# Unread TensorE products ahead of the waits of a transformer block's second half, 8 cores

**Trace summary.** One profiled execution on the slowest core, in us unless ns is written; L12 is line 12 of the kernel. 1 busy time (PEld: TensorE's weight loads), 2 busy tenths in 40 slices (PEclk: granted clock), 3 DMA queues, 4 the chain that ended last, 5 costly groups with the idle time before them and its releaser, 6 DMA issues. The chain is left out here.

```text
span 1390.2 us, 17421 instructions; the slowest of 8 cores (1373.6 to 1390.2 us)
## 1 busy us (share of the span) xinstructions
PE 1273.5 (92%) x6432; PEld 1054.3 (76%) x6432; DVE 957.9 (69%) x1397; ACT 567.6 (41%) x867; POOL 258.3 (19%) x360
## 2 busy tenths in 40 slices
PE   3797999999999999999999999999699888886996
PEld 1276788878888888888888887987587767785885
DVE  1798888778888788796565668877513335546884
ACT  3274222222222222323554544646512345546673
POOL 3344434334333443300000100000111001000000
PEclk9899999999999999999999999999899999876998
DMA  9833666666676676655897755863300000327791
GB/s 272 244 107 113 204 213 198 208 215 199 208 229 199 207 242 191 205 183 179 265 296 233 229 177 164 256 181 123 125 1 1 16 1 1 121 91 272 260 344 46
DMA packets 93716, 243.98 MB, mean 175 GB/s; under 512 B 11456, under 2 KB 25152, under 8 KB 90688
## 3 DMA queue, kind: packets, MB, share of 16 engines
q1 hardware_dynamic: 85888, 219.79, 49.6%
q0 software_dynamic: 7744, 23.08, 5.3%
HBM read 204.81 MB, written 38.01 MB: 175 GB/s over the span
## 5 line engine op out<-in xcount | busy, mean ns | idle before, releaser
L61 PE MATMUL bank<-b_hi,s_hi 128*128 128x512 f32 x620 | 245.8, 396 | 9.7 <-DVE s_lo L715 9.1
L62 PE MATMUL bank<-b_lo,s_hi 128*128 128x512 f32 x620 | 243.0, 392 | 0.0
L63 PE MATMUL bank<-b_hi,s_lo 128*128 128x512 f32 x620 | 242.2, 391 | 0.0
L61 PEld LDWEIGHTS bank<-b_hi,s_hi 128*128 128x128 f32 x620 | 117.4, 189 | 37.8 <-DVE s_lo L715 10.4
L63 PEld LDWEIGHTS bank<-b_hi,s_lo 128*128 128x128 f32 x620 | 117.1, 189 | 24.8
L62 PEld LDWEIGHTS bank<-b_lo,s_hi 128*128 128x128 f32 x620 | 117.4, 189 | 23.5 <-issue 1.1
L61 PE MATMUL bank<-yu_hi,yw_hi 128*128 128x512 f32 x308 | 120.6, 392 | 3.5 <-DVE yu_lo L1237 2.0
L356 DVE CUSTOM_DVE_ANT_0 ada_w<-ada_w,cond_context 128x1024 f32<-128x1024 f32 x80 | 98.3, 1229 | 33.8 <-DMA ada_w<-in_w_ada 33.5
L62 PE MATMUL bank<-yu_lo,yw_hi 128*128 128x512 f32 x308 | 119.9, 389 | 0.0
L63 PE MATMUL bank<-yu_hi,yw_lo 128*128 128x512 f32 x308 | 119.9, 389 | 0.0
L61 PE MATMUL bank<-bc_hi,s_hi 128*128 128x256 f32 x352 | 101.6, 289 | 11.7 <-DVE v L977 11.2
(11 more groups left out here) (358 smaller groups left out, 2946.3 us busy)
## 6 DMA issues: line engine op xcount, KB each, us to landing
ada_w<-in_w_ada SPq DMA_DIRECT2D x80, 512.0 KB, 4.3
w_raw<-in_f_in SPq DMA_DIRECT2D x44, 512.0 KB, 6.2
g_raw<-in_f_in SPq DMA_DIRECT2D x11, 2048.0 KB, 13.5
yu_raw<-u_op SPq DMA_DIRECT2D x77, 256.0 KB, 4.0
w2s<-in_f_out POOLq DMA_DIRECT2D x88, 128.0 KB, 3.5
w_s<-w2s POOLq DMA_DIRECT2D x44, 256.0 KB, 4.5
u_op<-v SPq DMA_DIRECT2D x44, 256.0 KB, 4.6
yw_raw<-w_s SPq DMA_DIRECT2D x44, 256.0 KB, 3.1
```

The source lines that it names most:

```text
L61: pe.matmul(acc, w[0], x[0], start=start, stop=False)
L62: pe.matmul(acc, w[0], x[1], start=False, stop=False)
L63: return pe.matmul(acc, w[1], x[0], start=False, stop=stop)
```

**Old kernel.**

| | us |
|---|---|
| time, median of 3 executions | 1431.22 |
| lowest, highest of them | 1387.01, 1528.27 |
| the profiled execution's own time | 1392.12 |
| its span (slowest core, core 2) | 1390.2 |
| spans of the 8 cores | 1373.6 to 1390.2 |
| mean granted TensorE clock of the cores | 0.955 to 0.963 of full |

**Computes.**

```python
a_lat = modulate(rmsnorm(h_lat, norm_pre[l, 1]), m_lat[3], m_lat[4])
a_ctx = modulate(rmsnorm(h_ctx, norm_pre[l, 1]), m_ctx[3], m_ctx[4])
# token_mixing: q, k, v and the gates from a @ w_in, then
mla_lat = blocked_attend(q_l, k_all, v_all)       # softmax(q k^T) v over 1280 tokens
gla_lat = gla_output(gla_bidirectional(...), lg)  # gated linear attention, both directions
y_lat = concatenate([mla_lat, gla_lat]) @ w_out
h_lat = h_lat + m_lat[5] * rmsnorm(y_lat, norm_post[l, 1])
h_lat = ffn_sublayer(h_lat, norm_pre[l, 2], norm_post[l, 2], ..., ffn2_w_in[l], ffn2_w_out[l])
```

**Patch.** A helper issues n float32 products of constants (the array of ones by the first 256 columns of the rope table) into a bank; each starts and stops its own sum, and nobody reads it. It is called at seven steps of `STEPS` with a table `BUSY` (step: bank claimed, n), ahead of the scores of head 2 and of the transposes of heads 1 to 7, ahead of the output projection, ahead of the transposes behind it, and ahead of the last group's transposes: 82 products in all. The bank is in most places one that a later step would claim next. The wait for the rope table moves from step `zo` to ahead of the list.

```diff
--- before.py
+++ after.py
@@ -1746,6 +1746,13 @@
 
 
         def second_tensor(pe):
+            def busy(acc, n):
+
+                for _ in range(n):
+                    pe.matmul(acc[:, 0:CTX], ones[:, :], rope[:, 0:CTX], start=True, stop=True)
+
+            BUSY = {("gT", 0): (("gv", 0), 14), ("zo", 0): (("gv", 0), 4), ("z", 3): (("gv", 4), 5), ("lv", 7): (("gv", 7), 6), ("kvs", 0): (("gv", 8), 3), ("z", 8): (("gv", 9), 2), ("kvs", 2): (("gv", 9), 3)}
+
             def h(i):
                 acc = claim(pe, ("h", i))
                 pe.wait_ge(u_s, U_ADDS + 27 + i)
@@ -1925,6 +1932,8 @@
 
             def s(h):
                 acc = wide_claim(pe, ("s", h))
+                if h == 2:
+                    busy(acc[:, 0], 3)
                 pe.wait_ge(q_lo_s, 1)
                 pe.wait_ge(rot_lo, 2)
                 if h % 2:
@@ -1938,6 +1947,8 @@
 
             def t_(h):
                 acc = flat(wide_claim(pe, ("t", h)))
+                if h:
+                    busy(acc, 3)
                 wide_freed(pe, ("s", h))
                 for t in range(TILES):
                     x = slice(t * P, (t + 1) * P)
@@ -1987,13 +1998,20 @@
                   "tm": tm, "lv": lv, "z": z, "E": E, "T": T, "S": S, "o": o, "kvs": kvs, "qT": qT, "q": q, "V": V,
                   "K": K, "s": s, "t": t_, "pv": pv, "row": row, "mT": mT}
 
-            for kind, i in MIX + STEPS:
+            for kind, i in MIX:
+                do.get(kind, skip)(i)
+            pe.wait_ge(rope_in, 16)
+            for kind, i in STEPS:
+                if (kind, i) in BUSY:
+                    room, n = BUSY[kind, i]
+                    busy(claim(pe, room), n)
                 do.get(kind, skip)(i)
 
 
             assert wide % 2 == 0
             pe.wait_ge(wide_free[0], wide // 2)
             y = flat(bank[:, 0:2])
+            busy(y, 4)
             for k in range(DK):
                 pe.wait_ge(wo_lo_s, k + 1)
                 pe.wait_ge(m_lo_s, 1)
@@ -2002,6 +2020,7 @@
                     last = split3(pe, y[:, x], (m_hi[:, k], m_lo[:, k]), (wo_hi[k % WO][:, x], wo_lo[k % WO][:, x]),
                                   k == 0, k == DK - 1)
                 last.then_inc(wo_mm, 1)
+            busy(bank[:, 5], 13)
             for x in range(2):
                 pe.wait_ge(own_sum, x + 2)
                 for k in range(4):
@@ -2052,6 +2071,7 @@
                     turn2(g - 1)
                 if g >= 2:
                     project2(g - 2)
+            busy(bank[:, 5], 4)
             turn2(GROUPS - 1)
             project2(GROUPS - 2)
             project2(GROUPS - 1)
```

**Estimate beforehand.** TensorE was taken to set the pace, but not alone, its clock halving after pauses for VectorE or ScalarE. From 1389 us, 15 us of clock gain less 3 us for attention gave 1377 us, range 1360 to 1432 us.

**Effect.** About level: a run takes 0.48% less time than it did.

The kernel takes 1382.92 us (median of 6 executions, 1380.70 to 1386.10); the ratio to the kernel before is 0.9952, with a 95% interval of 0.9937 to 0.9967: 6.7 us faster (0.0048 of 1391.6 us, the median of the 6 executions of before), about half of the 12 us forecast, and less than 2%. The medians themselves lie 8.7 us apart, because two of the six executions of before took 1431.22 and 1528.27 us; the ratio leaves such slow executions out.

A forecast was written before the change was run, and what follows sets the result against it.

The forecast's parts named there:

- the 12 us forecast: Whole kernel: net gain of 12 us off 1389 us, 15 us from the clock less 3 us charged for attention.
- That the clock is what comes back: Four low-clocked stretches, 44 us together: fillers keep TensorE's clock up, so real products behind pauses stop running at half speed.
- Half of the busy time times 60%, 15 us in all: Half of 30.3 us busy, 15 us, plus 10 us in the remaining tail; 60% of these 25 us counted.
- The waits hold the products: 82 unread products, 35 us of TensorE, mostly laid into waits, costing nothing there; 14 (6.0 us) into 7.9 us.
- the charge for attention: Ahead of seven transposes of probabilities: 9.0 us of products against 4.1 us waits; 3 us charged of 4.9 us surplus.
- The way to the other side: Fillers too few to hold the clock run at 0.86 us each, outlast waits, delay real products some 10 us: 1399 us.

**Why the direction was right and the size was double.**

**The main cause.** The kernel became 6.7 us faster (ratio 0.9952) because TensorE, kept busy through its pauses, ran more of the products behind them at 2.4 instead of 1.2 GHz in the parts ahead of and behind attention (54 us of time at half clock before, 13 us after), and it became no faster than that because the 24 unread products inside attention cost more than they gave back. Measured as means of eight cores, from the first transposes behind the second norm on, the part up to the query product went from 151.7 to 144.4 us, the part from attention's end to the last product from 126.4 to 121.7 us, and attention from 73.3 up to 77.7 us. With the 24 products of attention left out, the kernel took 1378.08 us, ratio 0.9911 (0.9890 to 0.9932): 12.4 us faster than the kernel before by the ratio and 10.2 us by the stages, and so near the 12 us forecast, though by another sum than the forecast's. With only those 24 it took 1395.86 us, ratio 1.0036, slower than before.

**That the clock is what comes back: right; shown by taking products out at one place, elsewhere read from the clock.** The prediction read four stretches at 0.50 to 0.61 of full clock, 30.3 us busy, and expected the products there to run faster. After the change these stretches show 0.83, 1.00, 0.76 and 0.87. Without the 58 products outside attention the parts ahead of it and behind it took 151.5 and 125.9 us, as before, so the gain hangs on these products. In a kernel without the products of attention, 6 others were taken out ahead of one such stretch, which begins with the products of the eighth level (step `lv` 7), and 9 of 14 ahead of another: the steps behind the 6 took 20.6 instead of 18.4 us, near the 21.0 us of before; each of the eight cores took at least 20.2 us. The 9 of 14 mattered little, 0.2 us up to the key transposes (step `kT`), as the clock then fell earlier and was back sooner. In the last part no group of products was taken out by itself. The Trainium skill, "TensorE: Matmul & The Clock Gate", Part 1, puts it as "the default state is throttled, and activity releases the throttle"; the trace agrees, in that behind the pause ahead of the eighth level the clock was 1.00 with the pause filled and 0.52 with it idle.

**Half of the busy time times 60%, 15 us in all: right in kind.** Outside attention 11.4 us came back (7.3 and 4.7 us, less 0.7 us in between). Half-clock time there fell from 53.7 to 13.0 us; half of the difference is 20.3 us, so a little over one half of what the clock alone would give reached the end. The rest is most likely time in which VectorE or ScalarE held the path; no run took that apart. The forecast counts from 1389 us, halfway between 1387.01 and 1392.12 us; that is 1389.6 us, which changes nothing here.

**The waits hold the products: right at the large pauses.** The 14 products laid ahead of the first transposes, 6.0 us by the forecast, went into a wait of 7.9 us, of which 1.8 us are left.

**The step that failed is the charge for attention.** The prediction set 9.0 us of products (21 of them; the three ahead of head 2's scores, 1.3 us, were left out) against 4.1 us of waits for the probabilities, took the waits as filled, and charged 3 us. It counted what the clock would give in attention with the rest. The stage as a whole lost 4.5 us. In the prediction's own terms the miss is larger: time at half clock in attention went from 22.9 us before to 15.5 us, worth up to 3.7 us. With the 11.4 us outside attention that makes the 15 us forecast, and the charge that stands against them is then about 8.2 us (4.5 and 3.7) instead of 3 us. That is an estimate from these numbers. The 24 products are 10.3 us, and they filled none of the three large waits: these were 1.85 to 1.87 us each without the products and 1.86 to 1.87 us with them. They are waits of the claim, for the bank's last reader, and the products stand behind the claim, because they write into its bank. Against the kernel without them, 2.1 us of other idle time went, about 5.2 us came back from the clock (15.5 instead of 27.1 us at half clock), and 3.0 us stayed. That size is known only roughly: it is 1.9 us against another kernel with the same attention code, and 4.7 us where these 24 alone were added to the kernel before. The other 1.4 to 1.5 us of the 4.5 stayed without any unread product in attention, and why is open. That the products stand behind these waits could have been read from the diff: in the function for the transposes the claim comes ahead of the new call, and in heads 2 and 4 the claimed banks belonged to scores that the releaser of the wait was still reading.

**The way to the other side, that the products hold no clock and only delay: it did not come for the kernel; in attention it may have come, in small.** With one product instead of three at each of the eight places, half-clock time stayed at 26.7 us (27.1 with none), while attention took 76.8 us, 2.1 us more than with none. The eight cores ran from 71.5 to 79.4 us there, so the direction is likely and the size uncertain.

**What stays open.** Twelve products put ahead of the claims, in another bank, did remove the three waits, but on the same core the waits ahead of the values' products grew from 3.7 to 5.9 us, and attention took 75.9 us against 74.7 us with none as means of eight cores (72.2 against 72.5 us on that core), a difference no larger than between two kernels with the same attention code. Whether any number of unread products pays in attention was not found. Nor is it known why, of eight cores with the same pause of 2.46 us, three went to half clock behind it (17.2 us from the query product to the first scores) and five did not (12.4 us). They were cores 1, 3 and 5 there and 2, 4 and 7 in the kernel without the products of attention, so it isn't tied to these cores. With the second part of that pause filled none fell there, six fell at the next one, and the whole from the first transposes on took 374.3 instead of 373.6 us.

**What to carry to other kernels.**

Unread products paid here where TensorE had one long wait and a dense run of its own work behind it. To fill a wait they must be issued ahead of the instruction that really waits, which may be the claim of the bank they write, so give them a bank that has long been read; that filling the waits then pays was not shown in attention. Charge each product at its full price (0.43 us here for 256 float32 columns) wherever the timeline shows no idle time that ends behind them, and test each stage by itself: here two stages gained 12.0 us and one gave back 4.5 us. When cores start a stage up to 13 us apart, compare stages from a common step, not spans.

**What the runs showed of the hardware.**

- A pause need not be long to cost the clock. In a part where TensorE was otherwise busy, the same pause of 2.46 us was followed by 0.50 on three cores and 1.00 on five; identical programs on eight cores part ways there by 4.8 us.
- Little filling held little: eight single products across attention left 26.7 of 27.1 us at half clock, as the mean of eight cores, and 24 products brought that down to 15.5 us.
- Filling one pause can move the fall to the next: with the second part of the pause of 2.46 us filled, the clock of core 7 was 1.00 up to 1152 us and 0.82 and 0.75 in the next 8 us.
- Besides full and half clock there is a granted level of 0.81 that no pause of TensorE explains. In one profile two pairs of cores (2 and 3, 6 and 7) were at it through the last network with TensorE busy 101.91 of 103 us, while core 0 of the same execution was at 1.00; the four took about 15 us longer there. What sets it off was not found.
